# Attention: two probability tiles are turned in a row, then two value products are made

## The edit

The queue `pending` holds tiles that are turned and not yet multiplied. Before, each new tile above two made the kernel multiply the oldest one. Now the queue grows to four, and then the two oldest are multiplied one after the other. The loop behind the walk, which empties the queue, is as it was.

```diff
@@ tile(J, n, key), in the program of TensorE
                 last.then_inc(turned, 1)
                 pending.append((J, n, key))
-                if len(pending) > LAG:
-                    values(*pending.pop(0))
+                if len(pending) == LAG + 2:
+                    for _ in range(2):
+                        values(*pending.pop(0))
```

## The computation

```python
def block_fn(qb):
    s_s = jnp.einsum('bqghd,bgqkd->bghqk', qblk, kg) * scale      # selected keys
    p_s = masked_softmax(s_s, smask).astype(vg.dtype)
    o_s = jnp.einsum('bghqk,bgqkd->bqghd', p_s, vg)
    s_w = jnp.einsum('bqghd,bkgd->bghqk', qblk, kwin) * scale     # window of 512 keys
    p_w = masked_softmax(s_w, wmask).astype(vwin.dtype)
    o_w = jnp.einsum('bghqk,bkgd->bqghd', p_w, vwin)
    return o_s, o_w
o = gates[..., 0:1] * o_cmp + gates[..., 1:2] * o_slc + gates[..., 2:3] * o_win
```

## Baseline

| | |
|---|---|
| time, median of 3 | 3256.73 us (3256.65 to 3258.81) |
| profiled execution, its span | 3252.6 us |
| TensorE busy over the span | 2980.1 us (92%) |
| VectorE busy | 1379.3 us (42%) |
| ScalarE busy | 1113.7 us (34%) |
| GpSimd busy | 979.9 us (30%) |
| attention stage, first to last transpose | 378.7 to 964.0 us |

### Its profile

One profiled execution on the slowest core, in us unless ns is written; L12 is line 12 of the kernel. 1 busy time (PEld: TensorE's weight loads), 2 busy tenths in 40 slices (PEclk: granted clock), 3 DMA queues, 4 the chain that ended last, 5 costly groups with the idle time before them and its releaser, 6 DMA issues. The chain is left out here.

```text
span 3252.6 us, 39418 instructions
## 1 busy us (share of the span) xinstructions
PE 2980.1 (92%) x13974; PEld 2390.3 (73%) x13974; DVE 1379.3 (42%) x1827; ACT 1113.7 (34%) x1882; POOL 979.9 (30%) x538
## 2 busy tenths in 40 slices
PE   7998498989889799999999599999996999999997
PEld 5886365656558688888888378788874888888885
DVE  2002777777765433333333711333227333333335
ACT  3233666666664322212221422311114222221222
POOL 1222534343424232233222232122323323223323
PEclk9999698989899899999999799899997999999998
DMA  3101200000003211111110321412204111111102
GB/s 116 45 29 27 47 6 10 6 12 4 13 16 143 105 47 44 39 64 40 50 39 13 129 78 58 156 52 77 77 26 176 39 64 52 39 39 64 45 20 110
DMA packets 82624, 180.09 MB, mean 55 GB/s; under 512 B 37250, under 2 KB 53954, under 8 KB 71618
## 3 DMA queue, kind: packets, MB, share of 16 engines
q1 hardware_dynamic: 82500, 178.59, 15.6%
HBM read 149.28 MB, written 29.29 MB: 55 GB/s over the span
## 5 line engine op out<-in xcount | busy, mean ns | idle before, releaser
L509 DVE TENSOR_TENSOR y<-y,banks 128x1024 f32<-128x1024 f32 x176 | 214.5, 1219 | 187.3 <-PE banks L566 183.3
L462 POOL TENSOR_TENSOR ffn_p_loa<-ffn_prod,ffn_p_hia 128x1024 fp32r<-128x1024 f32 x22 | 53.6, 2436 | 673.4 <-ACT ffn_p_hia L430 673.4
L1635 DVE TENSOR_TENSOR att_pT_lo<-banks,att_pT_hi 128x512 fp32r<-128x512 f32 (+1 forms) x296 | 202.7, 688 | 70.0 <-ACT att_pT_hi L1543 52.9
L297 PE MATMUL banks<-hT_hi,ffn_up_hia 128*128 128x512 f32 x704 | 218.2, 391 | 11.2 <-DVE ffn_up_loa L512 11.2
L495 DVE SCALAR_TENSOR_TENSOR ffn_conv_g<-banks,ffn_cur,ffn_conv_g 128x1023 f32<-128x1023 f32 x44 | 56.4, 1282 | 381.0 <-ACT ffn_conv_g L420 381.0
L297 PE MATMUL banks<-hT_hi,ffn_up_loa 128*128 128x512 f32 x704 | 217.6, 390 | 0.0
L297 PE MATMUL banks<-hT_lo,ffn_up_hia 128*128 128x512 f32 x704 | 217.6, 390 | 0.0
L1543 ACT ACTIVATE att_pT_hi<-banks 128x512 fp32r<-128x512 f32 (+1 forms) x296 | 176.6, 597 | 119.6 <-PE banks L1718 118.1
L297 PE MATMUL banks<-hT_hi,ffn_up_lob 128*128 128x512 f32 x704 | 216.8, 389 | 0.0
L297 PE MATMUL banks<-hT_hi,ffn_up_hib 128*128 128x512 f32 x704 | 216.7, 389 | 0.0
L297 PE MATMUL banks<-hT_lo,ffn_up_hib 128*128 128x512 f32 x704 | 216.7, 389 | 0.0
(11 more groups left out here) (274 smaller groups left out, 7191.3 us busy)
## 6 DMA issues: line engine op xcount, KB each, us to landing
ffn_raw_upa<-in_ffn_w_up SPq DMA_DIRECT2D x22, 1024.0 KB, 4.8
ffn_raw_upb<-in_ffn_w_up SPq DMA_DIRECT2D x22, 1024.0 KB, 4.8
ffn_raw_down<-in_ffn_w_down SPq DMA_DIRECT2D x22, 1024.0 KB, 4.7
x_mid<-norm_x SPq DMA_DIRECT2D x24, 512.0 KB, 2.6
norm_x<-x_mid SPq DMA_DIRECT2D x12, 1024.0 KB, 10.1
norm_x<-in_x SPq DMA_DIRECT2D x8, 1024.0 KB, 9.8
v_raw<-in_sg_w_v SPq DMA_DIRECT2D x16, 512.0 KB, 3.4
v_normed<-v SPq DMA_DIRECT2D x8, 1024.0 KB, 3.8
```

The costliest lines, as they stand in the source:

```text
L297: last = nc.tensor.matmul(chip.banks[:, first_bank + half, :], w[:, k, :], h[:, k, half * HALF:(half + 1) * HALF], start=(k == 0 and j == ...
L462: nc.gpsimd.tensor_tensor(p_lo[c][:], prod[:], p_hi[c][:].bitcast(F32), ALU.subtract).then_inc(prod_split, 1)
L509: nc.vector.tensor_tensor(y[:, t, :], y[:, t, :], pair(banks[:, b:b + 2, :]), ALU.add).then_inc(y_free, 1)
L1635: nc.vector.tensor_tensor(pT_lo[n % 2][0:rows, :], banks[0:rows, 4 + n % 2, :], pT_hi[n % 3][0:rows, :].bitcast(F32), ALU.subtract).then_i ...
```

## Forecast, written ahead of the run

TensorE was taken to bound the attention stage. Whole pairs 22 us plus cut pairs 23 us minus 6 us saved gave 39 us, lowered to +33 us for waits scores already had: 3290 us, range 3252 to 3330.

## Timing with the edit

New time over old: 1.0376, so slower.

| | before | after |
|---|---|---|
| time, median | 3256.7 us | 3379.92 us |
| lowest to highest | 3256.65 to 3258.81 | 3377.36 to 3382.71 |
| profiled execution, its span | 3252.6 us | 3381.0 us |
| attention stage, first to last transpose | 378.7 to 964.0 us | 380.5 to 1086.5 us |
| granted clock in the attention stage | 0.95 | 0.92 |

The kernel is slower by 123 us, ratio 1.0376 (95% interval 1.0361 to 1.0391). The loss lies in the attention stage: from first to last transpose it went from 585 to 706 us, which is 121 of the 128 us by which the two profiled spans differ. Behind the stage TensorE is busy for the same time in both (2152.3 and 2153.6 us). The forecast of 3290 us had the sign, but the time lies far above its range.

What follows compares the result with a forecast made beforehand.

Steps and rivals of the forecast that it cites:

- the change acts in the attention stage alone: Attention stage: nothing else is affected; TensorE sets the pace there, busy for 133 of 150 us in each middle stretch.
- 6 us net: TensorE, attention stage: 72 fewer steps from transposes to something else, at 0.085 us each, save 6 us.
- a pair cut by a score: Two tiles with a score made between them: 3.45 us of drain against 2.3 to 3; 0.3 us on each of 76.
- a whole pair: Two tiles with no score between them: banks and low buffers make TensorE wait 0.3 us on each of 72, 22 us.
- the forecast's own times: From a whole pair's second tile: 2.6 us of drain against 1.8 us of TensorE's work, or 2.3 with a score.
- wider scores hide part: In cut pairs, wider scores on TensorE hide part of the drain, so 0.3 us each, 23 us.
- some of the new waits would merge: Attention stage: something comes off the 39 us for waits that the scores already had, leaving +33 us.
- The sum for a cut pair: Two low parts with VectorE's maximum (0.70 us) and reciprocal (0.15 us) between: 3.45 us against 2.3 to 3.
- the way that the forecast had in mind: The next transpose into a bank waits for the low part, which waits for the value product of two tiles earlier.
- The two transpose banks: Turned tiles have two banks; both now fill before the first product, and the next transpose waits for their drain.

## Looking back

### Why the prediction had the direction right and the size wrong

The main cause of the 123 us: the change puts a value product off until the second tile of a pair has been transposed, while there are only two buffers for low parts (a low part is what the rounded high part of a tile leaves over). VectorE must wait for that product before it can write the low part of the first tile into the buffer that the product still reads, and everything behind it in VectorE's order waits too. VectorE's wait for value products went from 14.0 to 208.5 us. With four low and four high buffers in place of two and three, and the changed order kept, the kernel took 3268.58 us: 111 of the 123 us gone, while the old order with the same buffers took 3256.66 us, as without them.

Point by point:

- That the change acts in the attention stage alone, where TensorE sets the pace: right. The stage grew from 585 to 706 us, and TensorE's busy time behind it stayed the same (2152.3 and 2153.6 us).
- That a value product after another one is shorter, and that this gives 6 us net, as in a pair cut by a score the score follows transposes instead: about right. The mean of the high products fell from 484 to 465 ns, and to 455 ns with deeper buffers, 7.8 us over 264 of them. The widest high scores took 3.8 us more in return, which leaves 4 us.
- That a whole pair, with no score between its tiles, costs 0.3 us, or 0.22 us less the saving: right in size. With products put off only in such pairs (96 of them, more than the 72 of the forecast) the kernel was 24 us slower, 0.25 us each. There was luck in it: the forecast's own times left 0.3 us where a score covers part of the drain and 0.8 us where none does, and it took the smaller one for all.
- That a pair cut by a score costs 0.3 us too, 23 us in all, since "wider scores hide part": this is the step that failed. With products put off only across scores, in 72 places (the forecast had 76), the kernel was 92 us slower, 1.28 us each. The forecast's own times for such a pair, 3.45 us of drain against 2.3 to 3 us of TensorE's work, left 0.45 to 1.15 us; 0.3 us was put there on the ground that scores hide the wait.
- That some of the new waits would merge with those which the scores already had, 6 us: it went the other way. The idle time before the widest scores rose from 9.1 to 34.0 us.

The sum for a cut pair began at the second tile and treated the scores as work that fills the time. Two things were missing. First, VectorE stands from the first tile on, through the scores and the second tile: in one traced pair 2.89 us, as two scores and a wait of 0.63 us lie between the tiles. Second, the scores do not simply fill the time. A score needs the slot of an earlier one, which the exponential empties; the exponential needs the maximum; and the maximum is next behind the blocked low part on VectorE. In that pair the maximum of a score finished at about 641.2 us began at 644.55, its exponential at 645.40 after ScalarE had idled 3.62 us, and TensorE's next score at 646.33 after 0.99 us of idling. The wait runs in a ring through the three engines and comes back to the one that sets the pace.

That is one pair; the sums over the stage say how much each way carries. Of the 73 us that TensorE idles more, 28 us stand before scores, and 13 us before transposes of selected tiles whose probabilities came late from GpSimd, which come the later, the later the exponentials are. Another 29 us stand before transposes that wait for a low part (45.6 us against 16.5), which is the way that the forecast had in mind. No run closed one of these ways and left the others open.

In that pair no matmul steps ahead of another: the inputs of the value product were ready long before, as its low part had been written by 639.66 (638.97 + 0.69), and yet it began at 643.13, behind two scores and the second tile. The Trainium skill, in "TensorE: Matmul & The Clock Gate", section "Step-by-step: what each phase is for", says the same: matmuls stay in program order, and only weight loads are pulled ahead. By that rule, with which the trace agrees, whatever is written behind a stalled score waits with it.

Which wait matters was settled by deeper buffers for one kind of part at a time. Four low buffers with the three high ones brought the time to 3289.03 us; four high buffers with the two low ones to 3368.84 us. ScalarE's wait for products was 101.2 us in the first of the two, nearly the 120.5 us of the change, and a fourth high buffer gave only 20 us more.

The two transpose banks, which the forecast blamed beside the low buffers, are a small part: with the banks left at two and the buffers deepened, the changed order was 12 us slower than the old one. How much of these 12 us is the banks, and how much the scores behind transposes, stays open.

The lower clock is a further part. The granted clock of the stage was 0.92 against 0.95 before, and TensorE ran at one of two levels, full or half speed (2.4 or 1.2 GHz). A mean of 0.92 then means half speed for 0.08 / 0.5 of 714 us, about 114 us, against 0.05 / 0.5 of 591 us, about 59 us, before. Work at half speed takes twice as long, so the difference costs at most half of 55 us, some 27 us, as an estimate. It seems to follow from the waits: with four and four buffers under the changed order the clock was back at 0.94.

### What to carry to other kernels

Before a consumer is moved later in one engine's order, count the buffers that it frees. If its producer needs one of them before the consumer now comes, the producing engine stands, and with it everything behind in its order. Here the product was put off by one tile and two low buffers were too few; four were enough, and three were not tried. The length of a wait alone does not give its price: ScalarE waited 101.2 us for products, with exponentials behind them, and a further buffer gained 20 us, while VectorE's 208.5 us stood for most of the loss. Work that lies between the two moved parts is no cover when it depends on the blocked engine itself; here the same delay cost 0.25 us where nothing lay between and 1.28 us where a score did.

### What the runs showed of the hardware

In the kernel after, the traced pair is followed by a fall of the granted clock to 0.50, that is 1.2 in place of 2.4 GHz, although TensorE was busy again by then (start:end, length, then PE, PEld, DVE, ACT, POOL, granted clock, DMA share, GB/s):

```profile
644.00:645.00 1.00, 0.62 (x5) 0.32 (x4) 1.00 (x2) 0.00 (x0) 0.00 (x0) 1.00 0.00 0
645.00:646.00 1.00, 0.34 (x4) 0.10 (x1) 1.00 (x3) 0.60 (x1) 0.36 (x1) 1.00 0.00 0
646.00:647.00 1.00, 0.67 (x4) 0.39 (x4) 0.52 (x3) 1.00 (x4) 0.83 (x2) 1.00 0.00 0
647.00:648.00 1.00, 0.89 (x9) 0.75 (x9) 0.49 (x1) 1.00 (x3) 0.56 (x1) 0.94 0.00 0
648.00:649.00 1.00, 1.00 (x4) 0.86 (x4) 0.00 (x0) 0.03 (x1) 0.00 (x0) 0.50 0.00 0
...
651.00:652.00 1.00, 1.00 (x5) 0.44 (x3) 0.96 (x3) 0.74 (x2) 0.88 (x1) 0.86 0.00 0
```

TensorE was busy for 0.62, 0.34 and 0.67 us of the three microseconds from 644. The clock fell just before 648, and the weight loads of the value products went from 0.19 to 0.33 us. In the stretch from 651 to 652 the mean was 0.86 again. If the pauses brought the fall about, as the order of events and the clock of the whole stage suggest, a wait of TensorE has a second price behind it that no row of waits lists. This is one place in one trace, and no run tested it by itself.
